# The start of a hybrid decoder layer: another order of loads, scaling on GpSimd, and a first projection unit by halves of the tokens

## The chip, the cores and the metric

The kernel runs on one core of a Trainium2 chip. The metric is the time on the device in microseconds (us), the median of several runs. Engines: TensorE (PE; PEld for its weight loads), VectorE (DVE), ScalarE (ACT), GpSimd (POOL) and SyncE (SP), which issues nearly all DMAs. Each engine works through its own list in order and waits on semaphores.

## What is computed

One layer on 512 tokens of width 1024, all in float32, with 16 meta tokens put ahead of them. The part that matters here is the beginning:

```
h = concatenate([meta_tokens, x])            # 528 rows of 1024
u = h * rsqrt(mean(h * h) + eps) * g_mix     # RMSNorm
z = u @ w_in                                 # 1024 x 8192: conv value and gate, recurrence q, f, i, gate, two branch gates
```

Then come a convolution branch (31 taps per channel, layer norm, swish, a projection), a gated linear recurrence with 8 heads in chunks of 128 tokens, their gated sum through `w_o`, a mixture of 32 experts (4 per token, clamped SwiGLU), and a last RMSNorm of the 512 tokens.

## The kernel before

Every float32 product that is a projection is made of three passes with operands split in two: `hi` is a rounded copy made by ScalarE (a Copy with another type), `lo` the difference made by VectorE, and TensorE adds hi x hi, hi x lo and lo x hi.

**The start (lines 287 to 318, 402 to 448, 512 to 527, 867 to 878, 951 to 960, 1146 to 1194, 1333 and 1334).** SyncE loads the first two token tiles of 128 rows (`x_sb`), then all small parameters as 39 rows of 1024 (`rows`, in the profile `param_rows`): the 31 taps in one load, six single rows, and two rows of logits for lower bounds. Then it loads the other two token tiles, the 16 meta rows (`m_sb`), and four weight tiles of 512 KB (`mixer_weights`); each later weight tile waits until TensorE is done with the unit that used its buffer (`unit_done`). GpSimd makes constants: fills, the identity `ident`, and fourteen selects that make `masks`.

For each tile of rows ScalarE takes the mean square and its root (lines 876 and 868), VectorE the reciprocal and the product (1160 and 1162), TensorE turns the tile with eight transposes into PSUM (522), VectorE takes it out times `g_mix` into `u_fm` (1170), ScalarE makes `u_hi` (954), VectorE `u_lo` (1176). The parameter rows are turned in the same way first (515, 1147), since `g_mix` is among them and is wanted channel by channel. The order is tile 0, 1, 2, 3, meta. After that come the lower bounds (957, 1187 to 1194) and the split of the first four weight tiles (960, 1306).

**The units.** A unit is one projection of 128 columns for one head, over all tokens: eight units for each of eight heads, in the order `UNITS`. A unit that includes the meta tokens has 264 tokens in each of two PSUM banks, 48 matmuls in all; `z_unit` runs over the 128-row blocks of the weights, over the three passes, and over the two banks innermost (543 to 548). TensorE waits for all five tiles ahead of the first unit:

```
pe.wait_ge(sem("u_lo_ready"), NT + 1)
for u in range(NU):
    z_unit(0, u)
```

ScalarE copies the first unit out (890). From there on a head's units, the recurrence of the head before, and its convolution on VectorE are interleaved by hand; the experts follow, with their weights streamed through twelve buffers.

Of the kernel before, what the change touches and what calls it, by code (L numbers as in the profile page):

```python
# [16 lines left out]
ALU = mybir.AluOpType  # L17
# [51 lines left out]
def hybrid_block(nc, x, meta_tokens, lb_logits, g_mix, w_in, w_dw, b_dw, ln_g, ln_b, w_conv_out,  # L69
# [3 lines left out]
    with ctx:  # L73
# [176 lines left out]
        x_landed = [sem(f"x_landed{i}") for i in range(NT + 1)]  # L250
        w_landed = [sem(f"mixer_w_landed{u}") for u in range(MW)]
        raw_landed = [sem(f"raw_landed{s}") for s in range(RAW)]
        y4_landed = [[sem(f"y4_landed{i}"), sem(f"y4_landed{i}" + ("" if i in (1, 2) else "b"))] for i in range(NT)]
# [17 lines left out]
        block = ctx.enter_context(nc.Block())  # L271

# [15 lines left out]
        def _(sp):  # L288
# [98 lines left out]
            for i in range(NT):  # L387

                if i in (1, 2):
                    sp.dma_start(y4[i][:], y_rows_d[i]).then_inc(y4_landed[i][0], 16)  # L390
                else:
                    for b in range(2):
                        sp.dma_start(y4[i][:, 2 * b:2 * b + 2], y_rows_d[i][:, 2 * b:2 * b + 2]).then_inc(y4_landed[i][b], 16)
# [9 lines left out]
        def _(pool):  # L403
            g = nc.gpsimd
            g.memset(ones[:], 1.0).then_inc(sem("c_ones"), 1)
            g.memset(ones_d[:], 1.0 / D).then_inc(sem("c_ones"), 1)
            g.memset(eps_rms[:], RMS_EPS)
# [14 lines left out]
            g.memset(keep[:, META:TOK:P], 0.0).then_inc(sem("c_keep"), 1)  # L422

# [80 lines left out]
        def _(pe):  # L504
# [8 lines left out]
            pe.wait_ge(sem("rows_landed"), 16 * 8)  # L513
# [3 lines left out]
            for i in range(NT):  # L517
                pe.wait_ge(sem("x_normed"), i + 1)
                if i >= 2:
                    pe.wait_ge(sem("u_ready"), i - 1)  # L520
                for k in range(KD):
                    last = tr(ps[:, 2 * (i % 2) + k // 4, (k % 4) * P:(k % 4 + 1) * P], x_sb[:, i, k * P:(k + 1) * P])
                last.then_inc(sem("x_t"), 1)
            pe.wait_ge(sem("x_normed"), NT + 1)
            for k in range(KD):
                last = tr(ps[:, 4, k * META:(k + 1) * META], m_sb[0:META, k * P:(k + 1) * P])
            last.then_inc(sem("x_t"), 1)
# [92 lines left out]
            pe.wait_ge(sem("u_lo_ready"), NT + 1)  # L620
            for u in range(NU):
                z_unit(0, u)
# [229 lines left out]
            for i in range(NT):  # L852
                pe.wait_ge(y4_landed[i][0], 16)
# [10 lines left out]
        def _(act):  # L864
            A = act.activation

            def root(n, i):
                A(rstd[0:n, i:i + 1], ss[0:n, i:i + 1], ACT.Sqrt, bias=eps_rms[0:n, :]).then_inc(sem("x_root"), 1)

            act.wait_ge(sem("c_ones"), 4)  # L870
            for i in range(NT + 1):
                src, n = (x_sb[:, i, :], P) if i < NT else (m_sb[0:META, :], META)
                act.wait_ge(x_landed[i], 16)
                if i > 0:
                    act.wait_ge(sem("ss_ready"), i)
                A(junk[0:n, :], src, ACT.Square, scale=D ** -0.5, accum_out=ss[0:n, i:i + 1]).then_inc(sem("ss_ready"), 1)
                act.wait_ge(sem("ss_ready"), i + 1)
                root(n, i)
# [72 lines left out]
            for i in range(NT + 1):  # L951
                t = slice(META + i * P, META + (i + 1) * P) if i < NT else slice(0, META)
                act.wait_ge(sem("u_ready"), i + 1)
                A(u_hi[:, :, t], u_fm[:, :, t], ACT.Copy).then_inc(sem("u_hi_ready"), 1)
# [181 lines left out]
        def _(dve):  # L1136
# [8 lines left out]

            dve.wait_ge(sem("rows_turned"), 1)
# [18 lines left out]
            def turned(i):  # L1165
                n, t = (P, slice(META + i * P, META + (i + 1) * P)) if i < NT else (META, slice(0, META))
                src = (ps[:, 2 * (i % 2):2 * (i % 2) + 2, :].rearrange("p a (b c) -> p (a b) c", b=4) if i < NT else
                       ps[:, 4, 0:KD * META].rearrange("p (k n) -> p k n", k=KD))
                dve.wait_ge(sem("x_t"), i + 1)
# [3 lines left out]
            def u_low(i):  # L1173
                t = slice(META + i * P, META + (i + 1) * P) if i < NT else slice(0, META)
                dve.wait_ge(sem("u_hi_ready"), i + 1)
# [3 lines left out]
            for i in range(NT + 1):  # L1179
                if i < NT:  # L1180
                    normed(i + 1)
                turned(i)
# [508 lines left out]
```

## Time and profile before

| | |
|---|---|
| runs | 1938.9 us median of three (1937.9 to 1940.76) |
| profiled execution | 1935.8 us, of which 1932.9 us span |
| TensorE busy | 1825.1 us, 94% of the span |
| VectorE busy | 1621.4 us, 84% |
| ScalarE busy | 1138.6 us, 59% |
| GpSimd busy | 217.3 us, 11% |
| mean granted TensorE clock | 0.972 of full speed |

The span is what the profiler sees from the first to the last instruction; the execution's own time holds a little more on both sides. The busy shares are means over stages with different limits. All times inside the trace count from the start of the span.

### The profile page before, as it was taken

What the parts mean: (1) busy time and instruction counts of PE and PEld (TensorE: products, weight loads), DVE (VectorE), ACT (ScalarE), POOL (GpSimd) and SP (SyncE); (2) the same over time, 40 slices, a digit from 0 to 9 for tenths busy, and PEclk for the clock granted to TensorE, in tenths of its full rate; (3) what the DMA queues carried; (4) which work ended last, traced back from release to release, by engine and by line L of the source; (5) the groups of instructions that cost most, each with busy time, mean ns of one, the idle gap of its engine ahead of it and who ended that gap; (6) DMA issues with size and microseconds to landing.
All of it is one profiled execution on the core that took longest, in us unless ns stands there. A gap on an engine that the chain in (4) does not pass through costs nothing.

```text
span 1932.9 us, 27329 instructions
## 1 busy us (share of the span) xinstructions
PE 1825.1 (94%) x9412; PEld 1403.6 (73%) x9412; DVE 1621.4 (84%) x1574; ACT 1138.6 (59%) x867; POOL 217.3 (11%) x173
## 2 busy tenths in 40 slices
PE   4999999999888958999999999999999999999993
PEld 4999999989757846777777777777777777777761
DVE  4588888988877467898998998998998998998974
ACT  4543445444334116777777777777777777777751
POOL 1000000000000020112112111121121121121110
PEclk8999999999899968999999999999999999999997
DMA  3322222222124157999999999999999999999935
GB/s 106 88 77 65 76 65 76 76 66 75 66 75 154 66 219 290 367 360 370 369 359 372 355 367 370 360 364 373 359 368 363 362 361 382 359 365 370 363 126 235
DMA packets 169024, 485.01 MB, mean 251 GB/s; under 512 B 12137, under 2 KB 94057, under 8 KB 135392
## 3 DMA queue, kind: packets, MB, share of 16 engines
q1 hardware_dynamic: 161248, 465.71, 65.8%
q0 software_dynamic: 7744, 18.89, 2.9%
q8 instruction: 19, 0.31, 0.1%
q14 instruction: 13, 0.11, 0.0%
HBM read 476.16 MB, written 16.78 MB: 255 GB/s over the span
## 4 chain that ended last, share of the span: by engine, by line
PE 92%; DVE 3%; DMA 2%; ACT 1%; issue 1%; SPq 0%; POOL 0%; POOLq 0%; ACTq 0%; DVEq 0%
PE ps L546 19%; PE ps L780 18%; PE ps L781 18%; PE ps L782 18%; PE ps L649 4%; PE ps L509 3%; PE ps L555 3%; PE ps L790 2%; DMA chosen_outputs<-y_rows 1%; PE ps L707 1%; PE ps L805 1%; PE ps L709 1%; PE ps L708 1%; DMA param_rows<-in_lb_logits_dram 1%; PE ps L673 0%
## 5 line engine op out<-in xcount | busy, mean ns | idle before, releaser
L1551 DVE TENSOR_TENSOR weights_lo<-raw_weights,weights_hi 128x2048 fp32r<-128x2048 f32 x384 | 870.8, 2287 | 110.3 <-ACT weights_hi L1053 105.8
L1053 ACT ACTIVATE weights_hi<-raw_weights 128x2048 fp32r<-128x2048 f32 x384 | 736.4, 1919 | 282.5 <-PE ps L782 282.5
L780 PE MATMUL ps<-weights_hi,expert_rows_t_hi 128*96 128x512 f32 x1024 | 403.7, 394 | 0.0
L781 PE MATMUL ps<-weights_lo,expert_rows_t_hi 128*96 128x512 f32 x1024 | 401.8, 392 | 0.0
L782 PE MATMUL ps<-weights_hi,expert_rows_t_lo 128*96 128x512 f32 x1024 | 401.7, 392 | 0.0
L782 PEld LDWEIGHTS ps<-weights_hi,expert_rows_t_lo 128*96 128x96 f32 x1024 | 165.6, 162 | 70.6 <-issue 0.2
L781 PEld LDWEIGHTS ps<-weights_lo,expert_rows_t_hi 128*96 128x96 f32 x1024 | 165.8, 162 | 68.5
L780 PEld LDWEIGHTS ps<-weights_hi,expert_rows_t_hi 128*96 128x96 f32 x1024 | 165.8, 162 | 68.5
L546 PE MATMUL ps<-u_hi,mixer_weights_hi 128*128 128x264 f32 (+1 forms) x768 | 208.7, 326 | 5.6 <-DVE mixer_weights_lo L1306 5.6
L546 PE MATMUL ps<-u_lo,mixer_weights_hi 128*128 128x264 f32 (+1 forms) x768 | 205.7, 322 | 0.0
L546 PE MATMUL ps<-u_hi,mixer_weights_lo 128*128 128x264 f32 (+1 forms) x768 | 205.5, 322 | 0.0
L782 PE MATMUL ps<-weights_hi,hidden_t_lo 128*96 128x512 f32 x512 | 200.6, 392 | 0.0
L780 PE MATMUL ps<-weights_hi,hidden_t_hi 128*96 128x512 f32 x512 | 200.6, 392 | 0.0
L781 PE MATMUL ps<-weights_lo,hidden_t_hi 128*96 128x512 f32 x512 | 200.6, 392 | 0.0
L944 ACT ACTIVATE mixer_weights_hi<-mixer_weights 128x1024 fp32r<-128x1024 f32 x64 | 67.8, 1059 | 167.9 <-DMA mixer_weights<-in_w_in_dram 162.9
L1306 DVE TENSOR_TENSOR mixer_weights_lo<-mixer_weights,mixer_weights_hi 128x1024 fp32r<-128x1024 f32 x80 | 96.6, 1218 | 63.2 <-ACT mixer_weights_hi L944 50.4
L546 PEld LDWEIGHTS ps<-u_hi,mixer_weights_hi 128*128 128x128 f32 x768 | 128.3, 189 | 15.9 <-issue 5.7
L546 PEld LDWEIGHTS ps<-u_hi,mixer_weights_lo 128*128 128x128 f32 x768 | 127.9, 189 | 10.9
L546 PEld LDWEIGHTS ps<-u_lo,mixer_weights_hi 128*128 128x128 f32 x768 | 127.9, 189 | 10.0
L780 PEld LDWEIGHTS ps<-weights_hi,hidden_t_hi 128*96 128x96 f32 x512 | 82.6, 161 | 35.3
L781 PEld LDWEIGHTS ps<-weights_lo,hidden_t_hi 128*96 128x96 f32 x512 | 82.6, 161 | 35.2
L782 PEld LDWEIGHTS ps<-weights_hi,hidden_t_lo 128*96 128x96 f32 x512 | 82.6, 161 | 35.1
(254 smaller groups left out, 2184.8 us busy)
## 6 DMA issues: line engine op xcount, KB each, us to landing
raw_weights<-in_w_gate_up_dram SPq DMA_DIRECT2D x256, 1024.0 KB, 7.0
raw_weights<-in_w_down_dram SPq DMA_DIRECT2D x128, 1024.0 KB, 7.2
mixer_weights<-in_w_in_dram SPq DMA_DIRECT2D x64, 512.0 KB, 4.0
mixer_weights<-in_w_rnn_out_dram SPq DMA_DIRECT2D x8, 512.0 KB, 3.7
w_o_half<-in_w_o_dram SPq DMA_DIRECT2D x2, 2048.0 KB, 8.7
mixer_weights<-in_w_conv_out_dram SPq DMA_DIRECT2D x8, 512.0 KB, 3.8
chosen_outputs<-y_rows SPq DMA_DIRECT2D x4, 1024.0 KB, 13.1
chosen_outputs<-y_rows SPq DMA_DIRECT2D x2, 2048.0 KB, 14.7
```

The lines of the kernel that those rows point to most:

```text
L509: return pe.transpose(out, in_, ident[0:n, 0:n])
L546: last = mm(bank, lhsT=w[u % MW][:, k, :], rhs=t[:, k, tok], start=k == 0 and w is wm_hi and t is u_hi, stop=k == KD - 1 and w is wm_lo)
L555: last = mm(SC[bank][:, (n % 2) * 256 + c * 64:(n % 2) * 256 + (c + 1) * 64].rearrange("p (b m) -> p b m", m=LEVELS[n]), lhsT=keys, rhs=lv ...
L649: last = mm(ps[:, j % 4, :], lhsT=w[j % MW][:, k, :], rhs=t[:, k * SEQ:(k + 1) * SEQ], start=k == 0 and w is wm_hi and t is hi, stop=k == ...
L780: mm(out, lhsT=hi[:, k, 0:SLOTS], rhs=w_hi[:, s % SPL, w], start=False, stop=False)
L781: mm(out, lhsT=hi[:, k, 0:SLOTS], rhs=w_lo[s % RAW][:, w], start=False, stop=False)
L782: return mm(out, lhsT=lo[:, k, 0:SLOTS], rhs=w_hi[:, s % SPL, w], start=False, stop=stop)
L790: mm(ps[0:SLOTS, j, :], lhsT=sel_g[:, 0:SLOTS], rhs=b_hl[:, j * 512:(j + 1) * 512], start=True, stop=False)
L944: A(wm_hi[u % MW][:], wm[u % MW][:], ACT.Copy).then_inc(sem("mixer_hi"), 1)
L1053: A(w_hi[:, s % SPL, :], raw[s % RAW][:], ACT.Copy).then_inc(sem("hi_done"), 1)
L1306: TT(wm_lo[s % MW][:], wm[s % MW][:], wm_hi[s % MW][:].bitcast(F32), ALU.subtract).then_inc(sem("mixer_lo"), 1)
L1551: TT(w_lo[s % RAW][:], raw[s % RAW][:], w_hi[:, s % SPL, :].bitcast(F32), ALU.subtract).then_inc(sem("lo_done"), 1)
```

## The change

It touches the start, and at the end only which semaphores the last loads count on. In order of the diff: the meta rows are loaded right after the first two token tiles; the taps come as 16 and 15 rows; the other two token tiles are issued behind the first weight tile. The tiles are taken in the order 0, 1, meta, 2, 3. GpSimd sets the constant `eps_rms` first, and multiplies each tile of rows by its reciprocal root, ahead of the masks' selects. Transposes go to other PSUM banks, so that banks 0 and 1 are free for the first unit. ScalarE takes a root of a constant at its very start, and does roots, high parts and the first weight tile's high part in an order written out by hand; VectorE does likewise, with the first weight tile's low part ahead of the last token tile. The first unit runs over tokens 0 to 263 once three tiles and meta are split, then over 264 to 527.

```diff
+        ROW_TILES = (0, 1, NT, 2, 3)
...
             load_x(1)
-            for r, src in ((0, w_dw[0]), (R_BDW, b_dw), (R_GMIX, g_mix), (R_LNG, ln_g),
+            sp.dma_start(m_sb[0:META, :], meta_tokens).then_inc(x_landed[NT], 16)
+            for r, src in ((0, w_dw[0, 0:16]), (16, w_dw[0, 16:TAPS]), (R_BDW, b_dw), (R_GMIX, g_mix), (R_LNG, ln_g),
                            (R_LNB, ln_b), (R_BCO, b_conv_out), (R_GON, g_onorm), (R_LB, lb_logits)):
                 n = src.shape[0]
                 sp.dma_start(rows[r:r + n, :], src).then_inc(sem("rows_landed"), 16)
-            load_x(2)
-            load_x(3)
-            sp.dma_start(m_sb[0:META, :], meta_tokens).then_inc(x_landed[NT], 16)
...
+                if u == 0:
+                    load_x(2)
+                    load_x(3)
...
+            g.memset(eps_rms[:], RMS_EPS).then_inc(sem("c_eps"), 1)
...
+            for p, i in enumerate(ROW_TILES):
+                t, n = (x_sb[:, i, :], P) if i < NT else (m_sb[0:META, :], META)
+                pool.wait_ge(sem("x_rstd"), p + 1)
+                g.tensor_scalar(t, t, rstd[0:n, i:i + 1], None, ALU.mult).then_inc(sem("x_normed"), 1)
+                pool.wait_ge(sem("x_normed"), p + 1)
...
-            pe.wait_ge(sem("rows_landed"), 16 * 8)
+            pe.wait_ge(sem("rows_landed"), 16 * 9)
...
+            def turn_row_tile(p):
+                i = ROW_TILES[p]
+                pe.wait_ge(sem("x_normed"), p + 1)
...
+            for p in range(NT + 1):
+                turn_row_tile(p)
...
-            pe.wait_ge(sem("u_lo_ready"), NT + 1)
-            for u in range(NU):
+            def first_unit():
+                pe.wait_ge(sem("mixer_lo"), 1)
+                for c in range(2):
+                    pe.wait_ge(sem("u_lo_ready"), 3 if c == 0 else NT + 1)
+                    tok = slice(c * HALF, (c + 1) * HALF)
+                    for k in range(KD):
+                        mm(Z[0][:, c, 0:HALF], lhsT=wm_hi[0][:, k, :], rhs=u_hi[:, k, tok], start=k == 0, stop=False)
+                        mm(Z[0][:, c, 0:HALF], lhsT=wm_hi[0][:, k, :], rhs=u_lo[:, k, tok], start=False, stop=False)
+                        last = mm(Z[0][:, c, 0:HALF], lhsT=wm_lo[0][:, k, :], rhs=u_hi[:, k, tok],
+                                  start=False, stop=k == KD - 1)
+                last.then_inc(sem("unit_done"), 1)
+            first_unit()
+            for u in range(1, NU):
                 z_unit(0, u)
...
+            def mean_root(p):
+                i = ROW_TILES[p]
                 src, n = (x_sb[:, i, :], P) if i < NT else (m_sb[0:META, :], META)
                 act.wait_ge(x_landed[i], 16)
...
+            act.wait_ge(sem("c_eps"), 1)
+            A(ss[:, NT + 1:NT + 2], eps_rms[:], ACT.Sqrt)
+            mean_root(0)
+            mean_root(1)
+            mean_root(2)
+            u_high(0)
+            mean_root(3)
+            u_high(1)
+            u_high(2)
+            first_weights_hi(0)
+            mean_root(4)
+            u_high(3)
+            u_high(4)
...
+            for k in range(1, MW):
+                first_weights_hi(k)
             act.wait_ge(sem("lb_shifted"), 1)
             A(lbw[:, :, 2:4], lbw[:, :, 0:2], ACT.Exp).then_inc(sem("lb_exp"), 1)
-            for k in range(MW):
-                act.wait_ge(w_landed[k], 16)
-                A(wm_hi[k][:], wm[k][:], ACT.Copy).then_inc(sem("mixer_hi"), 1)
...
+            inverse_root(0)
             dve.wait_ge(sem("rows_turned"), 1)
...
-            def normed(i):
-                t, n = (x_sb[:, i, :], P) if i < NT else (m_sb[0:META, :], META)
-                dve.wait_ge(sem("x_root"), i + 1)
-                dve.reciprocal(rstd[0:n, i:i + 1], rstd[0:n, i:i + 1]).then_inc(sem("x_rstd"), 1)
-                dve.wait_ge(sem("x_rstd"), i + 1)
-                TS(t, t, rstd[0:n, i:i + 1], None, ALU.mult).then_inc(sem("x_normed"), 1)
...
-            normed(0)
-            for i in range(NT + 1):
-                if i < NT:
-                    normed(i + 1)
-                turned(i)
-                if i > 0:
-                    u_low(i - 1)
-            u_low(NT)
+            def mixer_low(n, s):
+                dve.wait_ge(sem("mixer_hi"), n + 1)
+                TT(wm_lo[s % MW][:], wm[s % MW][:], wm_hi[s % MW][:].bitcast(F32),
+                   ALU.subtract).then_inc(sem("mixer_lo"), 1)
+            inverse_root(1)
+            turned(0)
+            inverse_root(2)
+            turned(1)
+            u_low(0)
+            turned(2)
+            inverse_root(3)
+            u_low(1)
+            u_low(2)
+            mixer_low(0, 0)
+            turned(3)
+            inverse_root(4)
+            u_low(3)
+            turned(4)
+            u_low(4)
+            for n in range(1, MW):
+                mixer_low(n, n)
```

## Rows read from the trace of the kernel before

**Rows 1.** Page, part 4: the chain that ended last, shares of the span by engine.
```profile
PE 92%; DVE 3%; DMA 2%; ACT 1%; issue 1%; SPq 0%; POOL 0%; POOLq 0%; ACTq 0%; DVEq 0%
```

**Rows 2.** The chain, first 110 us: start us, us, what.
```profile
3.93 10.66 DMA param_rows<-in_lb_logits_dram
...
14.73 1.06 PE ps L509 x8
...
15.81 0.73 DVE params_fm L1147
...
17.03 0.08 DVE rstd L1160
...
17.95 1.99 PE ps L509 x8
...
19.95 1.22 DVE u_fm L1170
...
23.17 1.13 DVE u_lo L1176
...
33.58 1.23 DVE mixer_weights_lo L1306
...
34.95 47.16 PE ps L546 x288
```

**Rows 3.** Timeline, first 75 us: start us, us, engine, line, operation, idle before.
```profile
0.82 0.86 SPq L290 DMA_DIRECT2D x_sb<-in_x_dram  x2
...
4.26 1.28 ACT L876 ACT_TABLE_LOAD   x1 [4.26 <-DMA x_sb<-in_x_dram]
...
6.72 1.28 ACT L868 ACT_TABLE_LOAD   x1
...
8.21 1.04 ACT L876 ACTIVATE square_junk<-x_sb 128x1024 f32<-128x1024 f32 x1
...
9.38 0.29 ACT L868 ACTIVATE rstd<-sum_squares,eps_rms 128x1 f32<-128x1 f32 x1
...
15.73 1.06 ACT L876 ACTIVATE square_junk<-x_sb 128x1024 f32<-128x1024 f32 x1 [6.05 <-DMA x_sb<-in_x_dram]
...
21.21 1.06 ACT L954 ACTIVATE u_hi<-u_fm 128x1024 fp32r<-128x1024 f32 x1 [1.28 <-DVE u_fm L1170]
...
22.09 1.09 PE L509 MATMUL ps<-ident,x_sb 128*128 128x128 f32 x8 [0.86 <-DVE x_sb L1162]
...
42.34 0.61 ACT L890 ACTIVATE v_fm<-ps 128x528 f32<-128x528 f32 x1 [5.94 <-PE ps L546]
```

**Rows 4.** Stretches: length, busy us (instructions) by engine, granted clock, DMA share, GB/s.
```profile
12.00:13.00 1.00, 0.00 (x0) 0.00 (x0) 0.00 (x0) 0.00 (x0) 0.00 (x0) 1.00 0.06 25
13.00:14.00 1.00, 0.00 (x0) 0.00 (x0) 0.00 (x0) 0.00 (x0) 0.00 (x0) 1.00 0.07 29
```

**Rows 5.** Groups of GpSimd's instructions by line and shape: busy us, mean ns.
```profile
L427 POOL TENSOR_SCALAR_AFFINE_SELECT level_masks<-level_masks 128x64 f32<-128x64 f32 x7 | 2.5, 358 | 0.0
...
L458 POOL MEMSET expert_rows<- 128x1024 f32 x1 | 1.0, 956 | 8.3 <-DMA u_rows<-u_tm 8.3
...
L412 POOL TENSOR_SCALAR_AFFINE_SELECT ident<-ones 128x128 f32<-128x128 f32 x1 | 0.3, 287 | 0.1
```

**Rows 6.** Timeline of GpSimd, 710 to 735 us.
```profile
714.38 4.29 POOL L467 COPY gather_rows_now<-gather_rows 96x1 int32<-96x1 int32 x1 [8.91 <-DVE gather_rows L1543]
...
725.49 0.18 POOL L467 COPY gather_rows_now<-gather_rows 96x1 int32<-96x1 int32 x1 [4.81 <-PE ps L509]
```

**Rows 7.** Timeline of VectorE, 712 to 735 us.
```profile
714.14 4.48 DVE L1551 TENSOR_TENSOR weights_lo<-raw_weights,weights_hi 128x2048 fp32r<-128x2048 f32 x2
```

**Rows 8.** Stretches of the first unit at either clock, columns as in rows 4.
```profile
34.95:37.76 2.81, 2.81 (x13) 2.81 (x14) 2.81 (x3) 1.44 (x2) 0.00 (x0) 0.50 0.00 0
42.33:48.20 5.87, 5.87 (x49) 5.84 (x48) 0.54 (x1) 2.33 (x3) 0.00 (x0) 1.00 0.30 89
```

More of the change, by code:

```diff
@@ L248, in sem @@
             return sems[name]
-        x_landed = [sem(f"x_landed{i}") for i in range(NT + 1)]
+        x_landed = [sem(f"token_rows_landed{i}") for i in range(NT + 1)]
         w_landed = [sem(f"mixer_w_landed{u}") for u in range(MW)]
         raw_landed = [sem(f"raw_landed{s}") for s in range(RAW)]
-        y4_landed = [[sem(f"y4_landed{i}"), sem(f"y4_landed{i}" + ("" if i in (1, 2) else "b"))] for i in range(NT)]
+        y4_landed = [[(x_landed[i], 32), (x_landed[i], 32) if i in (1, 2) else (sem(f"y4_landed{i}"), 16)] for i in range(NT)]
         x_d = x[0].rearrange("(i p) d -> p i d", p=P)
@@ L271, in hybrid_block, with turned_bank @@
         block = ctx.enter_context(nc.Block())
+        ROW_TILES = (0, 1, NT, 2, 3)
+        def turned_bank(i):
+            return 4 if i % 2 == 0 else 2
         def wait_alone(eng, s, value):
@@ L516, in _ @@
             last.then_inc(sem("rows_turned"), 1)
[L517 to L522, printed above, removed]
+            def turn_row_tile(p):
+                i = ROW_TILES[p]
+                pe.wait_ge(sem("x_normed"), p + 1)
+                if i < NT:
+                    if i >= 2:
+                        pe.wait_ge(sem("u_ready"), i - 1)
+                    for k in range(KD):
+                        last = tr(ps[:, turned_bank(i) + k // 4, (k % 4) * P:(k % 4 + 1) * P], x_sb[:, i, k * P:(k + 1) * P])
+                else:
+                    for k in range(KD):
+                        last = tr(ps[:, 6, k * META:(k + 1) * META], m_sb[0:META, k * P:(k + 1) * P])
                 last.then_inc(sem("x_t"), 1)
[L524 to L527, printed above, removed]
+            for p in range(NT + 1):
+                turn_row_tile(p)
             ALL = (G_F, G_I, G_CG, G_CV)
@@ L618, in stage @@
                     mm(SC[1], lhsT=ones[:], rhs=rs[:], start=True, stop=True).then_inc(sem("norm_done"), 1)
-            pe.wait_ge(sem("u_lo_ready"), NT + 1)
-            for u in range(NU):
+            def first_unit():
[3 more added lines that the diff above has]
+                    tok = slice(c * HALF, (c + 1) * HALF)
+                    for k in range(KD):
+                        mm(Z[0][:, c, 0:HALF], lhsT=wm_hi[0][:, k, :], rhs=u_hi[:, k, tok], start=k == 0, stop=False)
[5 more added lines that the diff above has]
+            for u in range(1, NU):
                 z_unit(0, u)
@@ L852, in _ @@
             for i in range(NT):
-                pe.wait_ge(y4_landed[i][0], 16)
+                pe.wait_ge(*y4_landed[i][0])
                 if i >= 2:
@@ L1144, in both, with inverse_root @@
                 return t.rearrange("p (c n) -> p c n", c=2)
+            def inverse_root(p):
+                i, n = ROW_TILES[p], P if ROW_TILES[p] < NT else META
+                dve.wait_ge(sem("x_root"), p + 1)
+                dve.reciprocal(rstd[0:n, i:i + 1], rstd[0:n, i:i + 1]).then_inc(sem("x_rstd"), 1)
+            inverse_root(0)
             dve.wait_ge(sem("rows_turned"), 1)
@@ L1155, in _, with turned @@
             TT(lbw[:, :, 1], l1, lbw[:, :, 2], ALU.subtract).then_inc(sem("lb_shifted"), 1)
-            def normed(i):
-                t, n = (x_sb[:, i, :], P) if i < NT else (m_sb[0:META, :], META)
-                dve.wait_ge(sem("x_root"), i + 1)
-                dve.reciprocal(rstd[0:n, i:i + 1], rstd[0:n, i:i + 1]).then_inc(sem("x_rstd"), 1)
-                dve.wait_ge(sem("x_rstd"), i + 1)
-                TS(t, t, rstd[0:n, i:i + 1], None, ALU.mult).then_inc(sem("x_normed"), 1)
-            def turned(i):
+            def turned(p):
+                i = ROW_TILES[p]
@@ L1331, in chunk_work @@
                 conv_taps(g, 15, STEPS)
-            for n in range(MW):
-                mixer_low(n, n)
             dve.wait_ge(sem("lb"), 5)
```

46 lines of the change are left out of this document (21 added, 25 removed).

## The prediction

> **What bounds the kernel now.** I read the page first, for the chain that ended last: 92% of it is TensorE, so a change is worth what it takes out of the stretches in which TensorE waits [rows 1]. Then I read that chain in order of time over the first 110 us. It shows a start of 34.95 us in which TensorE does only transposes, and from 34.95 one unbroken piece of matmuls, 47.16 us long: all eight projection units of the first head [rows 2]. What ends this start early moves everything behind it by the same amount, since each later load waits for a unit that TensorE has finished. The mark that I carry through is the end of the first unit: ScalarE is released to copy it out at 42.34 us [rows 3].
>
> Inside the start the reader is to see three things. First, 10.66 us in which the parameter rows are awaited; they are there at 14.6, and only then are they turned and copied [rows 2]. Second, this is not a full memory system: from 12 to 14 us sixteen DMA engines are busy 0.06 to 0.07 in the mean, which is one engine of sixteen, at 25 to 29 GB/s [rows 4]. The third token tile, issued soon after the rows, is stuck behind this too: ScalarE has it only at 15.73, after 6.05 us of waiting [rows 3]. Third, from 17 us on VectorE is the serial engine: scale, turn out and split, tile by tile, and after that the constants and the first weights' low part, at 33.58 [rows 2].
>
> **The taps' load.** 124 KB of taps at 27 GB/s are 4.6 us of one engine. In two loads of 16 and 15 rows they are to be spread. The row shows one engine at work on a tail of 31-row and single-row loads [rows 4]. The Trainium skill ("DMA: Bandwidth & Descriptors", "Why a DMA increments its semaphore by 16 and not by 1") says that a load goes over the largest number of engines up to 16 that divides its outer size: 31 gives 1, 16 and 15 give 16 and 15. The trace agrees for 31. By the rule alone the two tap loads would take about one row's time each.
>
> When do the rows land then? SyncE issues two token tiles in 0.86 us [rows 3] and is through with the last row load's issue at 3.93 [rows 2]; the meta load (0.43, as a token tile) and one more tap load (at most the same) ahead of it make that 4.7. The first tile lands 3.44 us after its issue (0.82 to 4.26, [rows 3]), and 4.7 + 3.4 = 8.1. If only the taps' own 4.6 us vanish, it is 14.6 - 4.6 = 10.0. Below 6.0 an earlier landing gains nothing, because turning the rows (1.06) would end before the first tile is scaled at 7.05 (below). I take 7.5, near the end that the empty queue suggests; bounds 6.0 and 10.0.
>
> **Roots on ScalarE.** The table load of 1.28 us stood behind the first tile's landing at 4.26; another followed for the root [rows 3]. A root on a constant now draws its table ahead of the data, and the second tile's square shows that a square after a root needs no load: square to root is 8.21 to 9.67, 1.46 us [rows 3]. So the first root is done at 4.26 + 1.5 = 5.8, the second at 7.2, meta's at 8.7. With the reciprocal (0.08 in the chain, [rows 2]) and a handover GpSimd starts on the first tile at 6.0.
>
> **Scaling on GpSimd.** The trace has no such instruction there. A fill of 128x1024 takes 0.956 us, a select of 128x128, which also reads, 0.287 [rows 5]. With the 896 further elements at the fill's rate (0.93 ns each) that is 0.287 + 0.84 = 1.1; I take 1.05, between this and the fill. The lower end is 0.96, the fill; the upper is the 4.29 us that one GpSimd copy took [rows 6], of which more below. The first tile (6.0 to 7.05) is hidden by the rows' turn; the others I follow in the order written:
>
> Rows turned at 7.5 + 1.06 = 8.6; from the start of their copy to the next reciprocal it was 15.81 to 17.03, so 9.8. The first tile's eight transposes took 1.99, a later tile's 1.09 [rows 2, 3]; I take 1.99 throughout, 8.6 to 10.6, and turn-out by 11.85. The second reciprocal stands behind the copy, at 9.9: scaled 11.0, turned 13.05. VectorE's turn-out of the second tile (1.22) 14.3, low part of the first (1.13) 15.4, meta's turn-out, some 0.2, 15.65: these durations are the old ones, meta's an estimate from its eighth of a tile's width [rows 2]. Only now, at 15.75, comes the third tile's reciprocal. ScalarE has its root ready at 14.4: the first tile's high part (1.06, [rows 3]) to 12.9, and 1.46. That needs the tile landed by 12.9. The tile is now issued behind the first weights; should it still land at 15.73, it costs 1.5.
>
> **A lock that speaks against the change.** Right behind this reciprocal VectorE runs the low parts of the second tile and of meta and of the first weights, 1.13 + 0.2 + 1.23, each with both operands in SBUF, until 18.3. What does GpSimd do meanwhile? One row shows it: a copy of one element per partition, 0.18 us elsewhere, took 4.29, from 714.38 to 718.67 [rows 6], while two subtractions of this kind ran back to back from 714.14 to 718.62 [rows 7]. It was kept out of both. So I let the third tile's scaling wait to 18.35 and end at 19.4. Without a lock it ends at 16.85, and the end of the first unit, T, is 2.55 us earlier; let in between the first two subtractions, at 16.95, it ends at 18.0, and T is 1.4 us earlier. The Trainium skill ("SBUF — State Buffer", "Who interferes with whom") says that a two-operand VectorE operation and a GpSimd operation that reads exclude each other, whoever starts first holding the port for its whole instruction. By that GpSimd would be let in after one subtraction, the 1.4 us; the row shows two.
>
> From there: transposes (1.99) 21.4, turn-out 22.6, fourth reciprocal 22.75, scaling 23.85 (VectorE is idle then), transposes 25.85, turn-out 27.1, high part 28.15, low part 29.4.
>
> **The first unit by halves.** The first half needs only what is there at 18.3, but it stands behind the fourth tile's transposes in TensorE's order: 25.9. A matmul of the unit takes 0.216 us in the stretch at granted clock 0.50 (13 in 2.81) and 0.12 at 1.00 (49 in 5.87) [rows 8], so a half of 24 takes 5.2 or 2.9. I leave the low stretch's cost as it was, 13 matmuls: the first half takes 13 x 0.216 + 11 x 0.12 = 4.1 and ends at 30.0; the second, whose inputs are there at 29.4, follows with 2.9 to T = 33.0. All at 1.00 from 25.9: 32.4. All at 0.50: 25.9 + 10.4 = 36.3.
>
> **What is moved at no cost.** VectorE's first reciprocal now stands ahead of the rows' copy; it is done at 6.0, the copy cannot start before 8.6. The masks' fourteen selects on GpSimd (seven are 2.5 us, [rows 5]) now come after the scalings: done by 29 where VectorE wants them at 33; TensorE would feel it only from the fifth unit, some 17 us after T. The lower bounds' exponential with its table load on ScalarE follows the weights' high parts; it is wanted after the fourth unit. Weights two to four: their high parts end at 31.4, their low parts 30.7, 31.9 and 33.1, each ahead of its unit at T, T + 5.9 and T + 11. Behind SyncE's reordered loads stand these weights, wanted by ScalarE from 28.2 on, and the router's table, wanted long after. The shared semaphores at the end change no transfer.
>
> **The sum.** 42.34 - 33.0 = 9.3 us. The profiled execution took 1935.8 us, 1932.9 of it span; it becomes 1926.5. The median of the runs is 3.1 above it, 1938.9, and becomes 1929.6. This kernel's measurement tells no change from about 0.2%, or 3.9 us.
>
> **The rivals.** *No lock, or one that lets GpSimd in early* (T 30.45 to 31.6; 1927.1 to 1928.2; the last two tiles' transposes at 1.09 take another 1.8 off, 1925.3). For it: the third tile's scaling starts within 0.1 us of the first subtraction, and a gap before the weights' low part would let it in. Against: the 4.29 us copy. Chance 0.22.
> *The low clock holds through the whole first unit*: T = 36.3, 1932.9. For it: the granted clock was 0.50 ahead of the unit before as well. Against: there it was 1.00 again after 2.81 us of it. 0.10.
> *The rows land late*, at 10.0: all shifts by 2.5, 1932.1. 0.08.
> *GpSimd is slow*: the second, third and fourth tile's scalings stand in one chain, so each us more on one costs three. At 2.8 us T is 38.3 and 1934.9; from 2.9 to about 5.4 no change could be told; beyond 5.4, where T passes 46.2, it is slower by over 0.2%. For it: GpSimd's one-element copies reach 4.29 us. Against: those end with VectorE's subtractions, and every fill and select keeps to about 1 ns per element. 0.12: 0.04 still faster, 0.05 no change, 0.03 slower.
> *The gain is given back later*, by some wait that the chain of before hides behind the matmuls: 1935 to 1939. Against: the 47.16 us without a break. 0.06, of which 0.05 no change and 0.01 slower.
> The forecast itself: 0.42.
>
> **Chances and range.** Faster: 0.42 + 0.22 + 0.10 + 0.08 + 0.04 = 0.86; no change 0.10; slower 0.04. The forecast's own range is 1928 to 1932 (rows 6.0 to 8.5, clock). From 1925.3 to 1934.5 only the slow GpSimd and the give-back are left out, with the outer edges.
>
> **What would show it.** Right: the wait for the parameter rows ends near 7.5; no table load between the first landing and the first square; the third tile's scaling on GpSimd starts or ends only as VectorE's subtractions stop, near 18.3; scalings near 1.05 us; first matmul of the unit near 26, first copy-out near 33; behind it the pieces of the chain as long as before. Wrong: scalings of several us, rows landing at 10 or later, a TensorE wait between the first and second unit, or a stretch after the first unit longer than before.

## The result and the profile after

| | before | after |
|---|---|---|
| median, 20 runs of each on the same chips | 1938.63 us (1935.5 to 1941.12) | 1935.62 us (1931.16 to 1938.3) |
| ratio, 95% interval | | 0.9983 [0.9976, 0.9991] |
| profiled execution: time, span | 1935.8, 1932.9 us | 1935.49, 1932.8 us |
| T, end of the first projection unit | 42.34 us | 37.91 us |

The change makes the kernel faster by 3.0 us (1.7 to 4.65 by the interval). The forecast was 1929.6, a gain of 9.3, and its range ended at 1934.5: the sign was right, the size was less than a third, and the time lies outside the range. The gain is also below the 3.9 us that the prediction took for the least that can be told; it can be told because the interval over 20 runs of each is narrower than that. Of the 6.3 us that are missing, 4.9 went in the start (T was to be 33.0). For the other 1.4 the traces offer two losses in the last 65 us of the program, of 1.6 and 0.9 us, in places that no step of the forecast touched; together they are more than what is missing, so this part of the account is not exact.

The page's shares after, by engine, answer to [rows 1]. GpSimd is now on the chain that ended last, with 1%:

```profile
PE 92%; DVE 3%; DMA 2%; ACT 1%; issue 1%; POOL 1%; SPq 0%; POOLq 0%; ACTq 0%; DVEq 0%
```

The chain over the first 120 us, in order of time, answers to [rows 2] (start us, us, what):

```profile
4.92 3.29 DMA param_rows<-in_lb_logits_dram
...
8.35 1.06 PE ps L522 x8
...
10.89 2.85 POOL x_sb L434
13.79 1.99 PE ps L522 x8
15.80 1.22 DVE u_fm L1215
17.02 1.13 DVE u_lo L1222
...
18.59 3.79 POOL x_sb L434
22.43 1.98 PE ps L522 x8
24.44 1.23 DVE u_fm L1215
25.90 2.85 POOL x_sb L434
28.80 1.97 PE ps L522 x8
30.77 0.22 PE ps L645
...
37.88 39.86 PE ps L564 x240
```

Read it against the forecast's own list. The wait for the rows is 3.29 us instead of 10.66 and ends at 8.21. Behind it stands exactly the chain that was written down (scale, turn, turn out, low part, scale, turn, turn out, scale, turn), but each link on GpSimd is 2.85 us or more where 1.05 was put. Behind T the matmuls run on without a break, as before.

Three engines' timelines over the same stretch answer to [rows 3] (start us, us, engine, line, operation, idle before in brackets):

```profile
0.83 1.28 ACT L919 ACT_TABLE_LOAD   x1 [0.83 <-PEq L1732]
...
4.18 1.06 ACT L904 ACTIVATE square_junk<-x_sb 128x1024 f32<-128x1024 f32 x1 [1.85 <-DMA x_sb<-in_x_dram]
...
13.55 1.04 ACT L904 ACTIVATE square_junk<-x_sb 128x1024 f32<-128x1024 f32 x1
...
37.91 0.61 ACT L942 ACTIVATE v_fm<-ps 128x528 f32<-128x528 f32 x1 [0.41 <-PE ps L647]
```

The table load is out of the way at 0.83, the first tile's square starts as it lands, and the third tile's square starts with no wait: issued behind the first weights, this tile costs nothing. Now GpSimd, then VectorE:

```profile
5.96 2.85 POOL L434 TENSOR_SCALAR x_sb<-x_sb,rstd 128x1024 f32<-128x1024 f32 x1 [2.35 <-DVE rstd L1195]
...
13.83 2.83 POOL L434 TENSOR_SCALAR meta_sb<-meta_sb,rstd 16x1024 f32<-16x1024 f32 x1
18.59 3.78 POOL L434 TENSOR_SCALAR x_sb<-x_sb,rstd 128x1024 f32<-128x1024 f32 x1 [1.93 <-DVE rstd L1195]
25.90 2.84 POOL L434 TENSOR_SCALAR x_sb<-x_sb,rstd 128x1024 f32<-128x1024 f32 x1 [3.52 <-DVE rstd L1195]
```

```profile
18.34 1.41 DVE L1222 TENSOR_TENSOR u_lo<-u_fm,u_hi 128x1024 fp32r<-128x1024 f32 x2
19.68 2.04 DVE L1227 TENSOR_TENSOR mixer_weights_lo<-mixer_weights,mixer_weights_hi 128x1024 fp32r<-128x1024 f32 x1
...
26.79 1.30 DVE L1222 TENSOR_TENSOR u_lo<-u_fm,u_hi 128x1024 fp32r<-128x1024 f32 x1 [1.05 <-ACT u_hi L912]
```

A scaling takes 2.85 us alone, the same for 128 rows as for the 16 meta rows. Only the one from 18.59 takes more, 3.78: it starts while a subtraction is under way (the row from 18.34 holds two, and the first ends at 19.54). Its extra 0.94 us is what that subtraction had left. VectorE pays too: its subtraction of 1.23 elsewhere, begun at 19.68 while the scaling ran, takes 2.04. The one begun at 26.79, during the last scaling, takes 1.30, and that scaling is not longer.

Stretches answer to [rows 4] and [rows 8] (length, busy us and instructions of PE, PEld, DVE, ACT, POOL, granted clock, DMA share, GB/s):

```profile
7.00:8.00 1.00, 0.00 (x0) 0.00 (x0) 0.00 (x0) 0.97 (x4) 1.00 (x1) 1.00 0.67 147
...
30.42:33.41 2.99, 2.99 (x15) 2.99 (x14) 1.48 (x2) 1.35 (x2) 2.71 (x8) 1.00 0.00 0
```

While the last rows are awaited, sixteen engines are busy 0.67 where it was 0.06 from 12 to 14 us. The first weights and the later token tiles, issued from 5.22 on, can have a part in that, so the share alone does not show the rows spread. In the first unit, read the matmuls and not the clock's column: thirteen of them follow one another by 0.22 us in the chain, which is the spacing at 0.50 in [rows 8], and the others by 0.12, although this execution's record shows 1.00 there. 13 at that spacing is what the forecast kept; in two later executions of this kernel it was 15 and 6, so that it is just 13 here is luck.

### The profile page after: what moved, and what is told of

The parts are those of the page before. It is cut to its first block, busy times and chain, and to the rows that moved or that the text cites. A ratio compares the mean times of both kernels' runs of the same rounds, so it can differ in the third digit from the quotient of the medians.

```text
span 1932.8 us, 27333 instructions
## 1 busy us (share of the span) xinstructions
PE 1829.4 (95%) x9412; PEld 1405.3 (73%) x9412; DVE 1619.1 (84%) x1569; ACT 1137.2 (59%) x867; POOL 234.6 (12%) x178
## 4 chain that ended last, share of the span: by engine, by line
PE 92%; DVE 3%; DMA 2%; ACT 1%; issue 1%; POOL 1%; SPq 0%; POOLq 0%; ACTq 0%; DVEq 0%
PE ps L564 19%; PE ps L811 18%; PE ps L812 18%; PE ps L813 18%; PE ps L680 4%; PE ps L522 3%; PE ps L573 3%; PE ps L821 2%; DMA chosen_outputs<-y_rows 1%; PE ps L738 1%; PE ps L836 1%; PE ps L740 1%; PE ps L739 1%; POOL x_sb L434 0%; PE ps L704 0%
## 5 line engine op out<-in xcount | busy, mean ns | idle before, releaser
L564 PE MATMUL ps<-u_hi,mixer_weights_hi 128*128 128x264 f32 (+1 forms) x752 | 204.7, 326 | 0.0
```

The costliest lines, as they stand in the source:

```text
L564: last = mm(bank, lhsT=w[u % MW][:, k, :], rhs=t[:, k, tok], start=k == 0 and w is wm_hi and t is u_hi, stop=k == KD - 1 and w is wm_lo)
```

## The end of the program

The changed kernel was profiled three times (the last two below). Against the first profile of the kernel before, the same instructions start 4.4, 4.3 and 4.8 us ahead from 300 to 500 us, and 4.1, 3.8 and 2.4 ahead at 1870 us. From there each execution loses some 3.9 us to its end. ScalarE's timeline gives the last expert, between its two copies of an expert's result; here after and, in the second fence, before:

```profile
1865.55 1.02 ACT L1119 ACTIVATE expert_out<-ps 96x1024 f32<-96x1024 f32 x1 [3.54 <-PE ps L813]
...
1881.77 1.02 ACT L1119 ACTIVATE expert_out<-ps 96x1024 f32<-96x1024 f32 x1 [10.89 <-PE ps L813]
```

```profile
1869.61 1.02 ACT L1073 ACTIVATE expert_out<-ps 96x1024 f32<-96x1024 f32 x1 [3.55 <-PE ps L782]
...
1884.26 1.02 ACT L1073 ACTIVATE expert_out<-ps 96x1024 f32<-96x1024 f32 x1 [9.32 <-PE ps L782]
```

That is 16.22 us after and 14.65 before. The stretch inside it, after and then before, columns as above:

```profile
1869.00:1874.00 5.00, 5.00 (x17) 3.32 (x16) 4.49 (x2) 1.87 (x2) 0.00 (x0) 0.66 0.17 49
```

```profile
1873.00:1878.00 5.00, 5.00 (x23) 3.55 (x22) 4.49 (x2) 1.93 (x2) 0.00 (x0) 1.00 0.17 49
```

TensorE is busy without a gap in both, but finishes 17 matmuls instead of 23: the granted clock fell from 2.4 to 1.2 GHz for part of it, and from 1869.87 to 1873.28 eight matmuls, 0.23 us each elsewhere, take 0.43.

The second place is on GpSimd. The first row of each fence is the last scatter of an expert's rows, the second is SyncE's first load of the chosen rows, which waits for GpSimd to be through (two engines' timelines, after and then before):

```profile
1884.00 0.93 POOL L491 DMA_INDIRECT y_rows<-expert_out,scatter_rows_now  x1 [0.87 <-POOL scatter_rows_now L489]
...
1891.85 0.82 SPq L400 DMA_DIRECT2D chosen_outputs<-y_rows  x2
```

```profile
1886.49 0.93 POOL L478 DMA_INDIRECT y_rows<-expert_out,scatter_rows_now  x1 [0.87 <-POOL scatter_rows_now L476]
...
1893.27 0.82 SPq L393 DMA_DIRECT2D chosen_outputs<-y_rows  x2
```

7.85 us after, 6.78 before. The scatter lands 3.6 us after its start in both; the rest is GpSimd's walk through the loop of further passes, all empty, in which it only compares and branches. The gaps between its branches are 0.18 to 0.23 us in the chain after, the first 0.43, and 0.10 to 0.12 before. The experiments show that this goes with the instructions added on GpSimd.

## The experiments

Four explanations were tried for the start's 4.9 missing us. G: a scaling on GpSimd is slow by itself, and three stand in one chain. L: GpSimd and VectorE keep each other out. R: the loads set the start whatever the engines do. B, for the rest: the gain is given back later. T before is 42.34, after 37.91. Each T in the table is of one profiled execution. Two more of each kernel gave 42.23 and 43.32 before, 38.04 and 37.53 after, so less than about a microsecond of T is not to be read.

| kernel | T, us | median, us | kernel before beside it | ratio, 95% |
|---|---|---|---|---|
| changed, scaling on VectorE | 30.47 | 1925.6 | 1937.67 | 0.9931 [0.9918, 0.9943] |
| before, taps in two loads only | 35.38 | 1931.1 | 1937.67 | 0.9962 [0.9948, 0.9975] |
| changed, VectorE, tiles early | 30.09 | 1925.16 | 1937.67 | 0.993 [0.9915, 0.9944] |
| changed, first unit whole | 42.86 | 1940.39 | 1937.67 | 1.0009 [1.0, 1.0019] |
| before, scaling on GpSimd only | 47.09 | 1944.32 | 1938.52 | 1.003 [1.0021, 1.004] |
| changed, taps in one load | 43.31 | 1941.22 | 1938.52 | 1.001 [0.9999, 1.002] |
| changed, roots' reciprocals early | 32.96 | 1928.56 | 1938.52 | 0.9951 [0.9934, 0.9968] |

**Scaling back on VectorE.** GpSimd's loop is removed; VectorE scales behind its reciprocal:

```diff
-                g.tensor_scalar(t, t, rstd[0:n, i:i + 1], None, ALU.mult).then_inc(sem("x_normed"), 1)
...
+                dve.wait_ge(sem("x_rstd"), p + 1)
+                TS(t, t, rstd[0:n, i:i + 1], None, ALU.mult).then_inc(sem("x_normed"), 1)
```

> The changed kernel with the scaling given back to VectorE, right behind each reciprocal; all else as changed. In the changed kernel one scaling on GpSimd takes 2.85 us, and the second, third and fourth tile's stand in one chain. Theory G (the size of the GpSimd scaling is what is missing from the forecast): VectorE's 0.75 instead of 2.85, and no exclusion of 0.94; the first unit ends at 31 to 32.5 instead of 37.9, the time falls by about 6 us against the changed kernel and by 9 to 11 against before. Theory L (only the exclusion between GpSimd and VectorE's subtractions costs): the end falls by 1 to 2 us. Theory R (loads and order limit the start, whoever scales): it stays within 1 us of 37.9.

Its chain, first 40 us:

```profile
10.83 0.76 DVE x_sb L1193
...
16.31 0.75 DVE x_sb L1193
...
20.78 0.76 DVE x_sb L1193
```

T is 7.4 us earlier than with GpSimd, and the time 12.1 us below the kernel before. The same three links are 0.75 us. This refutes R: with the same loads the start can be that much shorter. Three times 2.1 us are 6.3, and 0.94 is what the third scaling lost beside VectorE. T is even earlier than the 31 to 32.5 expected. The prediction's own sum comes close to the 30.47: 33.0, with 0.85 more for the rows, 0.3 less for each of three scalings and no lock (2.55 less), is 30.4.

**Only the taps' load split.** In the kernel before:

```diff
-            for r, src in ((0, w_dw[0]), (R_BDW, b_dw), (R_GMIX, g_mix), (R_LNG, ln_g),
+            for r, src in ((0, w_dw[0, 0:16]), (16, w_dw[0, 16:TAPS]), (R_BDW, b_dw), (R_GMIX, g_mix), (R_LNG, ln_g),
...
-            pe.wait_ge(sem("rows_landed"), 16 * 8)
+            pe.wait_ge(sem("rows_landed"), 16 * 9)
```

> The kernel before with one edit: the taps as 16 and 15 rows. Theory G: the load alone is worth the 6.4 us by which the rows land earlier, and the rest of the change costs; the rows land at 7.5 to 8.3, the first unit ends at 35.5 to 36.5, earlier than in the changed kernel (37.9), and the time is 6 us below before. Theory R (the tokens' landing or ScalarE's roots, with their table loads, come next): the rows land as early, but the first unit ends at 38 to 41.

```profile
4.44 3.06 DMA param_rows<-in_lb_logits_dram
...
27.91 10.11 PE ps L546 x70
```

The chain's wait for the rows is 3.06 us, the first unit starts at 27.91 instead of 34.95, and T is 7.0 earlier; the time is 6.6 lower. Two lines of the change do more than twice what the whole of it does.

**VectorE scales, tiles and reciprocals early.** From the first experiment's kernel, token tiles 2 and 3 are loaded ahead of the weights, and all reciprocals and scalings stand ahead of the low parts:

```diff
+            load_x(2)
+            load_x(3)
...
+            inverse_root(1)
...
+            inverse_root(3)
...
+            inverse_root(4)
```

> The changed kernel with the scaling on VectorE, the third and fourth token tile loaded ahead of the first weights, and the reciprocals and scalings as early as their roots are there, the first two ahead of the parameter rows' copy. Theory G: nothing of the scalings is left on the path; the first unit ends at 28 to 30, 12 to 14 us before the kernel before, and the time falls by about as much. Theory B (part of what the start gains is given back at the end of the kernel): the start ends as early, but the time falls by clearly less than the start, 9 us or less.

```profile
20.12 1.15 DVE mixer_weights_lo L1225
21.31 0.59 PE ps L639
```

The first matmul of the unit starts at 21.31, some 2 us earlier than in the first experiment, now released by the first weights' low part on VectorE. T gains only 0.4: from 21.31 to 27.10 us TensorE's granted clock is 0.50, and 26 matmuls take 5.79 us there. Between 1925.16 and 1925.6 no difference can be told. By their medians these two, this one and that of the first experiment, are the fastest kernels, and both beat the kernel before and the changed one. T is 12.25 us earlier than before and the time 12.5 lower, so nothing is given back at the end here: B does not hold of an early start as such.

**The first unit whole.** In the changed kernel, the first unit waits for all tokens again:

```diff
-            first_unit()
-            for u in range(1, NU):
+            pe.wait_ge(sem("u_lo_ready"), NT + 1)
+            for u in range(NU):
```

> The changed kernel with the first unit in one piece again, behind all five tiles. In the changed kernel the first half runs in the shadow of the fourth tile's turn-out and split and ends as these do. So the halves are worth what the first half takes: the first unit begins at about 34.5 and ends at 41 to 42 (7.4 us for a unit that begins at granted clock 0.50, as before), 3 to 4 us later than 37.9. If the halves are worth nothing, it ends within 1 us of 37.9.

T is 4.95 later, more than the 3 to 4 expected, the first matmul at 34.85 instead of 30.42. Of this, 4.4 is the later start; the rest is that some 19 matmuls at 0.22 us were run here where it was 13. So the halves are worth 4 to 5 us. That is about the start's whole gain: without them the changed kernel is no faster than before.

**Only the scaling on GpSimd.** In the kernel before, GpSimd's loop is put in ahead of the masks, and VectorE's scaling is taken out:

```diff
+            for i in range(NT + 1):
+                t, n = (x_sb[:, i, :], P) if i < NT else (m_sb[0:META, :], META)
+                pool.wait_ge(sem("x_rstd"), i + 1)
+                g.tensor_scalar(t, t, rstd[0:n, i:i + 1], None, ALU.mult).then_inc(sem("x_normed"), 1)
...
-                TS(t, t, rstd[0:n, i:i + 1], None, ALU.mult).then_inc(sem("x_normed"), 1)
```

> The kernel before with one edit: the five scalings moved to GpSimd, the order of everything else as before. Theory G: 2.85 in place of 0.75 in each tile's round of reciprocal, scaling, transposes and turn-out; VectorE's own rounds become longer than its work, and the first unit ends 4 to 6 us later, at 46 to 48 instead of 42.3; the time rises by as much. Theory L (GpSimd's price comes only from meeting VectorE's subtractions): most of the scalings meet none and take about 1 us; the first unit ends within 1 us of 42.3.

```profile
17.24 5.79 POOL L427 TENSOR_SCALAR x_sb<-x_sb,rstd 128x1024 f32<-128x1024 f32 x2 [13.64 <-DVE rstd L1166]
...
31.11 2.83 POOL L427 TENSOR_SCALAR meta_sb<-meta_sb,rstd 16x1024 f32<-16x1024 f32 x1 [0.58 <-DVE rstd L1166]
```

Here, too, a scaling is 2.8 to 2.9 us, the meta rows' like a full tile's. T is 4.75 later and the kernel 5.8 us slower. So G holds without any other part of the change.

**Forms of instruction on GpSimd.** Five operations on a tile of zeros, in the idle time of GpSimd in the kernel before; nothing else is changed:

```diff
+            step(g.tensor_scalar(flat[:, 0:256], flat[:, 0:256], ones[:, 0:1], None, ALU.mult))
+            step(g.tensor_scalar(flat, flat, ones[:, 0:1], None, ALU.mult))
+            step(g.tensor_scalar(flat, flat, 1.0, None, ALU.mult))
+            step(g.tensor_scalar(flat[0:META, :], flat[0:META, :], ones[0:META, 0:1], None, ALU.mult))
+            step(g.tensor_copy(flat[:, 256:512], flat[:, 0:256]))
```

> The kernel before with five more GpSimd instructions ahead of the masks, while VectorE does nothing: a product with one number per partition over 256 and over 512 elements, the same over 512 with a constant, over 512 on 16 partitions, and a copy of 256; all on zeros that stay zeros. Theory G: the price goes with the elements per partition, 2.8 ns each: 0.7, 1.45, and 1.45 on 16 partitions as well. If instead it is a fixed start, the first two differ by less than 0.3. If the price lies in the operand per partition, the product with a constant takes 0.5 to 0.7. The copy has no arithmetic; if it takes 0.3, the arithmetic is what costs.

```profile
3.58 0.93 POOL L433 TENSOR_SCALAR scores_t<-scores_t,ones 128x256 f32<-128x256 f32 x1
4.61 1.56 POOL L434 TENSOR_SCALAR scores_t<-scores_t,ones 128x512 f32<-128x512 f32 x1
6.26 1.49 POOL L435 TENSOR_SCALAR scores_t<-scores_t 128x512 f32<-128x512 f32 x1
7.85 1.55 POOL L436 TENSOR_SCALAR scores_t<-scores_t,ones 16x512 f32<-16x512 f32 x1
9.46 0.40 POOL L437 COPY scores_t<-scores_t 128x256 f32<-128x256 f32 x1
```

From 256 to 512 elements the product takes 0.63 us more, 2.5 ns per element, with 0.3 us that don't grow. A constant in place of a number per partition saves 0.07; sixteen partitions save nothing; a copy of the 256 elements takes 0.40 where the product takes 0.93. So reading and writing the elements does not account for the price; what in the product does was not separated. This kernel ran once, in 1936.97 us with T at 42.55.

**The taps in one load.** The changed kernel with the 31-row load:

```diff
-            for r, src in ((0, w_dw[0, 0:16]), (16, w_dw[0, 16:TAPS]), (R_BDW, b_dw), (R_GMIX, g_mix), (R_LNG, ln_g),
+            for r, src in ((0, w_dw[0]), (R_BDW, b_dw), (R_GMIX, g_mix), (R_LNG, ln_g),
...
-            pe.wait_ge(sem("rows_landed"), 16 * 9)
+            pe.wait_ge(sem("rows_landed"), 16 * 8)
```

> The changed kernel with the taps in one load of 31 rows again. The split alone was worth 7.0 us on the kernel before. If it is worth the same here, the rows land at 14.5 to 15.5 and the first unit ends at 44 to 45, later than in the kernel before (42.3): all that the changed kernel gains would come from this one line. If the changed start no longer hangs on the rows, it ends at 38 to 40.

```profile
4.35 9.48 DMA param_rows<-in_lb_logits_dram
```

The wait is back at 9.48 us and ends at 13.8, earlier than the 14.5 expected; T is 5.4 later, and the kernel is no faster than before. Like the halves, this split alone is worth as much as the changed kernel gains.

**Reciprocals early, scaling on GpSimd.** In the changed kernel VectorE takes the second and third reciprocal ahead of the rows' copy, and the later two ahead of the low parts:

```diff
+            inverse_root(1)
+            inverse_root(2)
...
+            inverse_root(3)
```

> The changed kernel, scaling on GpSimd, with VectorE's reciprocals moved ahead so that GpSimd gets its next tile earlier: the second and meta's ahead of the rows' copy, the third ahead of the first low part, the fourth behind the first weights' low part. Theory G with the chain of three: two of the three scalings leave the path, the first unit ends at 33 to 34.5 instead of 37.9, and the time falls by 3.5 to 5 us against the changed kernel. If GpSimd's use costs by contention with VectorE instead, more of it now lies beside the subtractions, and the end stays above 36.5.

GpSimd's timeline, and two rows of VectorE's:

```profile
5.95 5.79 POOL L434 TENSOR_SCALAR x_sb<-x_sb,rstd 128x1024 f32<-128x1024 f32 x2 [2.35 <-DVE rstd L1195]
11.83 2.83 POOL L434 TENSOR_SCALAR meta_sb<-meta_sb,rstd 16x1024 f32<-16x1024 f32 x1
16.31 3.67 POOL L434 TENSOR_SCALAR x_sb<-x_sb,rstd 128x1024 f32<-128x1024 f32 x1 [1.65 <-DVE rstd L1195]
```

```profile
16.06 1.21 DVE L1224 TENSOR_TENSOR u_lo<-u_fm,u_hi 128x1024 fp32r<-128x1024 f32 x1
17.38 2.14 DVE L1224 TENSOR_TENSOR u_lo<-u_fm,u_hi 128x1024 fp32r<-128x1024 f32 x2
```

The second tile's scaling now lies beside the rows' load, the third beside VectorE's own work, and both leave the chain; only the fourth, 2.85 us from 20.90, is still on it. T falls by 4.95 to 32.96, though each scaling is as slow as it was. The third takes 0.83 more; when it started, a subtraction was under way that ended at 17.27, 0.96 later. VectorE's next two take 2.14 instead of 1.41, now on the chain. L is there, and it is a matter of a microsecond. By the ratios the time is some 6 us below the changed kernel's, more than the 3.5 to 5 expected; the last expert takes 14.63 here and not 16.22.

**Both kernels again.** The changed kernel and the kernel before, unchanged, twice more each.

> The changed kernel as it is, for a second profiled execution. In the first, TensorE's lead of 4.4 us over the kernel before held to 650 us, was 4.05 at 1855 us and was gone at the end: the last expert's matmuls and the last half of the combination fell into two stretches of 3.4 us at the granted clock 0.50 (1869.9 and 1910.8 us). If these stretches belong to that execution, they fall elsewhere this time: the first unit's end is again at 37.9, the last expert's matmuls take 0.23 us each, and the tail from 1860 us on is as long as before, so that the lead at the end is near 4 and the time near 1932. If the change gives back its lead at the end, by a wait or by where it puts the tail, the lead is again lost between 1860 us and the end, and the time is again 1935 to 1936.

> The same kernel a third time, for the same question: the low-clock stretches in the tail at other places and the lead kept (their place is of the execution), or the lead lost between 1860 us and the end again (the change gives it back there).

The runs took 1935.38 and 1937.09 us, and the last expert took 16.21 and 16.22 us. Counted from the copy of the expert before, the stretch begins at 4.3 us and ends at 7.7 to 8.0 in three executions of three, so the reading that it belongs to one execution fell.

> The kernel before as it is, for a second profiled execution. All three profiled executions of the changed kernel had TensorE at the low clock for a short stretch in the last expert's matmuls and again in the last half of the combination, and lost 4.0 us there against the one profiled execution of the kernel before; a start ahead by 4.1 to 5.0 us was used up. If that loss belongs to the changed kernel's timing, the kernel before has the last expert's matmuls at 0.23 us in this execution too, and its tail from 1870 us on is as in the first, while what its median has above its first profiled execution (2.8 us) lies in the stages between 500 and 780 us. If any execution of either kernel can have it, the kernel before shows such a stretch in one of the two new executions, and the tail is no loss of the change.

> The same kernel a third time, for the same question: the tail from 1870 us on as in the first execution (the loss belongs to the changed kernel's timing), or with low-clock stretches in the last expert and the combination's end (it does not).

They took 1938.03 and 1937.34 us, the last expert 14.64 and 14.65. In all eight kernels of the experiments above, those with parts of the change among them, it is 14.63 or 14.64. So 1.57 us are lost in the changed kernel alone, in each of its three profiled executions, and not in one that differs from it by a single part. Why the clock falls there stays open: no kernel delayed the tail by itself.

The combination's last part on TensorE is another matter: 7.13 us, but 8.67 to 8.78 in the three of the changed kernel, and also 8.68 in the kernel that scales on VectorE and 10.19 in one of the three of the kernel before. Either kind can have it; three executions of three against one of three do not show whether the changed kernel has it more often.

From the last scatter to SyncE's first load it is 6.74 to 6.79 us in the six executions without such products on GpSimd (three of the kernel before, the split alone, both that scale on VectorE) and 7.80 to 7.85 in the eight with it, even where it is five small operations on zeros. From the last expert's result to the combination's last part this leaves 0.9 us: 28.1 to 28.6 against 29.1 to 29.3. That it goes with five instructions and their waits added on GpSimd is shown; that they must be products is not, and how they lengthen a loop 1850 us later is not.

## Why the prediction was wrong, step by step

**The step that failed: "Scaling on GpSimd".** I took 1.05 us, from a fill and a select [rows 5], with 0.96 and 4.29 as ends. It is 2.85. The forecast's own sentence, that "each us more on one costs three", then gives 3 x 1.8 = 5.4 us later in T. The rival that said so, with 2.8 us and 1934.9, is close to what happened; I gave it 0.12. That its time fits so well is in part luck: the lock was smaller than put, and the end of the program lost time that this rival did not count. What I held against it, that "every fill and select keeps to about 1 ns per element", was about other work: neither multiplies. The trace of before has no arithmetic on GpSimd, so rows of moves and fills could not bound it from above, and the chain of three made it the largest uncertainty of the sum. The Trainium skill ("GPSIMD Engine Reference", "Elementwise — side-by-side cycle accounting") gives 4497 ns for an addition of two tensors with 2048 elements per partition; half of it, 2.2 us as an estimate for 1024, is nearer to the 2.85 measured than my rows were. For bodies of one or two operations the same section states 1.03 cycles per element, 0.86 ns as an estimate at the 1.2 GHz that the page gives; the runs here don't agree, if the product is such a body: they show 2.5 ns per element.

**Rows.** To land at 7.5, from 6.0 to 10.0; landed at 8.21, and TensorE took them at 8.35. That is 0.85 us of T. The prediction's sum had the last row load's issue end at 4.7, as it read the 3.93 of [rows 2] as an end; that load's issue starts there, and after the change it starts at 4.92. That the taps' split brings the rows in earlier is shown by the wait and two experiments (T 7.0 us earlier in the kernel before, 5.4 in the changed one).

**The lock.** Forecast: kept out until VectorE is through, T later by 2.55 us. Measured: GpSimd started at 18.59, while the subtractions from 18.34 ran, and ended 0.94 later than alone; VectorE's next subtraction took 0.81 longer, off the chain. So this term was too large by 1.6. The rival that let GpSimd in after the first subtraction fits better: it took 1.4 us off T, and here and in the kernel with early reciprocals GpSimd lost 0.94 and 0.83 us where the subtraction under way had 0.95 and 0.96 left. That it stood still just that long is an argument from these lengths, as the rows do not show the inside of an operation. The Trainium skill ("SBUF — State Buffer", "Who interferes with whom") calls the port pair that the two engines share an exclusive lock, and says of VectorE's two-port modes that the first to issue holds it for its whole instruction. GpSimd's losses agree with that. VectorE's do not: it is never blocked for as long as GpSimd's operation lasts, with 1.30 us beside 2.84 and 2.04 beside 3.78. The 4.29 us copy of [rows 6] was no guide to a long operation.

**The sum of T.** 33.0 + 0.85 (rows) + 5.4 (scalings) - 1.6 (lock) = 37.65; 37.91 was measured, and the remainder is handovers of some 0.1 us ahead of each scaling.

**What held.** The order of the chain; the roots (first done at 5.65, forecast 5.8; third tile's square without a wait); the first unit (7.1 us from the last transposes' end to T, forecast 7.1, with 13 matmuls at 0.22 us, a number that changes from execution to execution); no wait of TensorE behind the first unit; the masks hidden.

**The rival that was underrated: "The gain is given back later".** I gave it 0.06 and argued from the unbroken 47 us of matmuls. It happened, not by a wait behind the matmuls but in the last 65 us: 1.6 us by the clock in the last expert, 0.9 by GpSimd's empty passes. 4.4 - 1.6 - 0.9 = 1.9, at the lower side of the measured 1.7 to 4.65. Without the 1.6 it would be 3.5, which lies in that interval too, so the times alone don't show that loss; the profiles do. What single executions take between 500 and 800 us differs by up to 2.1 us within one kernel, and three profiles of each don't settle the rest.

## What to carry to other kernels

Price work that moves to another engine by a row of the same kind of work on that engine; where there is none, multiply the open bound by the number of times it stands in the chain before choosing a value. Try the cheapest part of a change alone: here the split of one load alone gave 6.6 us, and with all the other parts and GpSimd's scaling 3.0 were left. Compare the starts of the same instructions along the whole program, in several executions, before calling a later loss chance.

## What the runs showed of the hardware that was not expected

- A product with a number per partition on GpSimd takes 0.93, 1.56 and 2.85 us for 256, 512 and 1024 fp32 elements per partition, whether on 16 or 128 partitions. On VectorE the last is 0.75, 3.8 times less. A copy of 256 elements on GpSimd takes 0.40.
- GpSimd and VectorE, both on SBUF, lengthened each other's operations: 2.85 to 3.78 and 1.23 to 2.04 us. GpSimd lost about what VectorE's subtraction under way had left, 0.94 and 0.83 us; VectorE's subtractions begun during a product lost 0.81 and 0.73, or less than 0.1.
- A fall of TensorE's clock came back at the same matmuls in three of three executions of one kernel (1.57 us), and in none of the eleven profiled of the others, five of which differ from it in the first 45 us alone.
- Five instructions added on GpSimd at the start go with 1.05 us more in a loop of empty passes at its end, in eight executions of eight.
